# A hybrid decoder step on one Trainium2 core: the state-space stage shared out anew between GpSimd, VectorE and ScalarE

## Chip, core, metric

The kernel runs on one core of one Trainium2 chip. The metric is the device time of one execution in microseconds (us), a median over several executions. The engines are PE (TensorE matmuls; PEld is its weight load), DVE (VectorE), ACT (ScalarE), POOL (GpSimd) and SP (SyncE, which here only issues DMAs). They run side by side and meet at semaphores.

## What is computed

One layer for 256 prompt tokens and 8 x 4 sample tokens (T = 288), model width 1024, all in f32:

```python
xn = RMSNorm(x);  q, k, v, u = split(xn @ w_in)
a  = sliding_window_attention(QKnorm(q), QKnorm(k), v, sinks)   # window 128; the samples have caches
h_t = A h_{t-1} + B u_t;  y = Re(C h) + D u                     # S5: diagonal complex A, 32 groups x 64 states
s  = GLU(GELU(y) @ w_glu)
x  = x + concat[RMSNorm(a), RMSNorm(s)] @ w_out
x  = x + MoE(RMSNorm(x))                                        # top 4 of 32 experts, clamped SwiGLU
```

A is `exp(lambda * dt)`, one complex number per state: a magnitude `mag` and an angle with cosine and sine.

## The kernel before

Every engine has its own program, written out in order by hand; `wait_ge` on a semaphore is the only link between two engines, and an engine that waits holds up all that stands behind it in its program. The work up to about 210 us is the layer ahead of the experts: projection, attention and state space interleaved. From there to the end the 32 experts run, with weights streamed from HBM through two rings (`gu_ring`, `dn_ring`). SP issues the first loads of these rings when the GLU's matmuls are done (L436: `glu_done`), since the rings lie over the buffers of the stages before.

The state-space part is computed in chunks of L = 4 tokens. States lie as 16 tiles (ST) of 128 partitions. These steps are spoken of below:

- DVE computes the parameters (L1309 to L1348; the last are small copies `mag`, `p_tab`, `a_st`), then `row_product` four times (L1356 to L1369), which gives `W1c`, the input weights times powers of A. SP copies each of them to `W1` by DMA (L412 to L416). Then DVE scales the projected u into `uN` (L1374), which reads PSUM.
- `power(d)`, d = 0 to 3 (L1378 to L1389): V[d+1] = V[d] times A, from V[0] = C, which ACT placed at L1015. Two products over 128x1024 elements and two sums over 128x512 for each d. PE needs V in `kernels()` (first three powers) and in `outputs(j)` (all).
- `vv` (L1396), between power 2 and power 3: the mean squares for the norm of q and k. ACT turns it into `1/sqrt` (`rsqrt`, L1048), DVE then scales q and k (L1577, L1578), and then PE computes the attention scores, `score(0)` to `score(11)`. For each, DVE masks and takes the maximum (`masked_scores(n)`, L1517, reading PSUM); two PSUM banks alternate, so that PE's score n waits for DVE's n - 2.
- Tables: `powers` (L1398) multiplies up the cosine and sine of angles in `p_tab`, `e_tab`, `f_tab`; `start_tables` also gives `mag4`; `angle_table` (L1437) makes from them `E`, cosine and sine of 64 angles for each state. `E` lies over `uN`, so the table waits for ACT's `u_ready` (16 copies of `uN` into `U4`). `sample_start` and `skip_selector` are small.
- ACT computes `r_scan` (L1058, L1059), the factors of the scan, in 16 instructions, ahead of the softmax. `r_scan` lies over `xg`, which the projection reads, hence the wait for `proj_done` 6.
- PE's order: projection, two transposes of `W1c` around that of v, six scores, `kernels()` (the convolution within a chunk), `inputs(0)` (the states' inputs of tiles 0 to 7), six scores, transposes of the softmax's weights, `inputs(1)`, `values`, `outputs`.
- DVE's order after the q and k scaling: p tables, v copies, six masked scores with the e tables between them, maxima, f tables, `sample_start`, `skip_selector`, `skip_term`, `angle_table`, six masked scores, maxima, half of `toeplitz`, `recur(0)`, `recur(1)` (rotation by `E`, scan with `r_scan`, rotation back into `Hin`), then the output pieces.
- POOL has little: it clears `Tz` (L1927), to which ACT and DVE then copy the kernels (`toeplitz_block`), and at the end it issues the DMA of `h_last`.
- SP loads the first half of `w_out` (L421) at about 41 us, the buffer at W16 being free of the parameters by then.

The lines that set the old order of the powers and of `vv`:

```python
for d in range(L):
    power(d)
    if d == 2:
        dve.wait_ge(S("ms_ready"), 2)
        dve.wait_ge(S("vs_ready"), 5)
        X.tensor_tensor(vv[:], vv[:], wide(ms[:], 1, 5), ALU.add).then_inc(S("vv_ready"), 1)
```

Of the kernel before, what the change touches and what calls it, by code (L numbers as in the profile page):

```python
# [28 lines left out]
T = NP + NSAMP  # L29
# [43 lines left out]
def build(nc, a):  # L73
# [21 lines left out]
    s_p1 = sb("s_p1", [8, 2 * P], GU + 4096)  # L95
    pT = sb("pT", [42 * P], GU + 16384)
    s_s = sb("s_s", [2, SAMPLE_KEYS], GU + 40960)
    E = sb("E", [2, ST, PC], GU + 49408)
    yT = sb("yT", [CT, T], GU + 49408)
    uN = sb("uN", [CT, L, NC], GU + 49408)  # L100
    kT = sb("kT", [T], GU + 57600)
# [74 lines left out]
    w_r = sb("w_r", [KT, NE], o); o += 1024  # L176
    assert base + o <= nc.sbuf_usable_end, (base + o, nc.sbuf_usable_end)

    par = sb("par", [3, NPAR], W16)
    par_t = [sb(f"par_t{k}", [NPAR], W16 + 3 * sz(NPAR) + k * sz(NPAR)) for k in range(11)]  # L180

# [217 lines left out]
    @block.sync  # L399
    def _(sp):  # L400
        for h in range(2):
            sp.dma_start(xT[:, 4 * h:4 * h + 4, :], a["xT"][:, 4 * h:4 * h + 4, :]).then_inc(x_in[h], 16)
        for c in range(CT):
            sp.dma_start(w_in[:, c], a["w_in"][:, c]).then_inc(wu_in[c], 16)
        for c in range(3):
            sp.dma_start(w_in[:, 4 + 2 * c:6 + 2 * c], a["w_in"][:, 4 + 2 * c:6 + 2 * c]).then_inc(wq_in[c], 16)
        sp.dma_start(cacheK[:], a["cacheK"]).then_inc(S("cache_in"), 16)
        sp.dma_start(cacheV[:], a["cacheV"]).then_inc(S("cache_in"), 16)
        sp.dma_start(w_r[:], a["w_r"]).then_inc(S("late_in"), 16)
        sp.dma_start(b_gu[:], a["b_gu"]).then_inc(S("late_in"), 16)  # L410
        sp.dma_start(b_dn[:], a["b_dn"]).then_inc(S("late_in"), 16)
        for d in range(L):  # L412
            tau = L - 1 - d
            sp.wait_ge(S("w1c_ready"), d + 1)
            for j in range(4):
                sp.dma_start(W1[32 * tau:32 * tau + 32, j], W1c[32 * j:32 * j + 32, d]).then_inc(S("w1_in"), 16)  # L416
        sp.wait_ge(S("v_zero_ready"), 2)
        sp.dma_start(mask_p[:], a["mask_p"]).then_inc(S("mask_in"), 16)
        sp.dma_start(mask_s[:], a["mask_s"]).then_inc(S("mask_in"), 16)

        sp.dma_start(w_out[:], a["w_out"][:, 0:CT]).then_inc(S("wout_in"), 16)  # L421
        sp.wait_ge(S("qk_ready"), 2)
        sp.wait_ge(S("v_tok_ready"), 3)
        sp.wait_ge(S("v_ready"), 1)
        sp.dma_start(a["new_k"][:], kT[:, P:T]).then_inc(S("out_done"), 16)
        sp.dma_start(a["new_v"][:], vT[:, P:T]).then_inc(S("out_done"), 16)
        sp.wait_ge(S("cache_in"), 32)
        sp.dma_start(a["roll_k"][:], cacheK[:, :, NS:WIN]).then_inc(S("out_done"), 16)
        sp.dma_start(a["roll_v"][:], cacheV[NS:WIN]).then_inc(S("out_done"), 16)

        sp.wait_ge(S("x_ready"), 2)
        sp.dma_start(w_glu[:], a["w_glu"]).then_inc(S("wglu_in"), 16)
        sp.wait_ge(S("outA_done"), KT)
        sp.dma_start(w_out[:], a["w_out"][:, CT:2 * CT]).then_inc(S("wout_in"), 16)

        sp.wait_ge(S("glu_done"), 8)  # L436
        sp.wait_ge(S("out_done"), 64)
        load_first(sp)
        sp.wait_ge(S("sn_ready"), CT)
        sp.dma_start(entries[:], a["entries"]).then_inc(S("late_in"), 16)  # L440
        load_others(sp)

        sp.wait_ge(S("list_ready"), 1)
        n = sp.alloc_register("sp_items")
        x_reg = sp.alloc_register("sp_expert")
        sp.reg_load(n, flag[0:1, 0:1])
        with sp.If_cmp(n, 0, "IS_GT"):
            with sp.Fori(0, n) as j:
                sp.reg_load(x_reg, list_e[0:1, bass.ds(j, 1)])
                x = sp.snap(x_reg, min_val=0, max_val=NE - 1)  # L450
                for k in range(8):

                    sp.wait_ge(S("gu_used"), j * 8 + (8 * (NE - 1) + k + 1))
                    load_gu(sp, x, k)
                for c in range(4):
                    sp.wait_ge(S("dn_used"), j * 4 + (4 * (NE - 1) + c + 1))
                    load_dn(sp, x, c, 0)
        sp.wait_ge(S("result_ready"), 1)
        sp.dma_start(a["y"][:], xT[:]).then_inc(S("out_done"), 16)
        sp.wait_ge(S("out_done"), 16 * 5)  # L460
# [3 lines left out]
    def _(pe):  # L464
# [66 lines left out]
        def kernels():  # L531

            pe.wait_ge(S("v_tok_ready"), 3)
            pe.wait_ge(S("v_power"), L - 1)
            pe.wait_ge(S("bt_ready"), 2)
            for q in range(CT):
                for x in range(2):
                    for j in range(4):
                        last = mm(pb[7][32 * j:32 * j + 32, q * P:(q + 1) * P], bT[:, x, q, 32 * j:32 * j + 32],
                                  V[:, 4 * q + j, x, 0:L, :].rearrange("p d c -> p (d c)"), x == 0, x == 1,  # L540
                                  tile_position=(0, 32 * j))
            last.then_inc(S("k_ready"), 1)
# [106 lines left out]
            values(n)  # L649
        pe.wait_ge(S("tz_ready"), 16)  # L650
        pe.wait_ge(S("hin_ready"), 2)
        outputs(0)
        outputs(1)
        pe.wait_ge(S("a_part_ready"), 2)
# [318 lines left out]
    def _(act):  # L973
# [78 lines left out]
        act.wait_ge(S("qk_ready"), 1)  # L1052
        A(q_s[:].rearrange("p (i q) -> p i q", i=CT), qT[:, :, NP:T], ACT.Copy).then_inc(S("qs_ready"), 1)

        act.wait_ge(S("const_in"), 96)
        act.wait_ge(S("mag4_ready"), 1)
        act.wait_ge(S("proj_done"), 6)
        for t in range(ST):  # L1058
            last = A(r_scan[:, t], wide(scan_pat[:, 0:T:L], 1, 2), ACT.Copy, scale=mag4[:, t:t + 1])  # L1059
        last.then_inc(S("r_scan_ready"), 1)  # L1060

        def softmax_part(n):

            if n == 0:
# [231 lines left out]
    def _(dve):  # L1296
        X = nc.vector

        def link(ins):
            ordered(dve, "dve", ins)  # L1300
# [44 lines left out]
        X.tensor_copy(p_tab[:, 0, :, 0], cn[:, 0:ST])  # L1345
        X.tensor_copy(p_tab[:, 1, :, 0], sn[:, 0:ST])
        X.tensor_copy(a_st[:, 0], are[:, 0:ST])
        X.tensor_copy(a_st[:, 1], aim[:, 0:ST])  # L1348

        def z(ap):  # L1350
            return wide(ap[:, ST:].rearrange("p (c s) -> p c s", c=CT), 2, 2)
# [22 lines left out]
            X.tensor_tensor(uN[:, c].rearrange("p l c -> p c l"), pb[c][:, 0:T].rearrange("p (c l) -> p c l", l=L),  # L1374
                            r_mix[:].rearrange("p (c l) -> p c l", l=L), ALU.mult).then_inc(S("un_ready"), 1)
        X.tensor_scalar(ms[:], ms[:], EPS, None, ALU.mult).then_inc(S("ms_ready"), 1)

        def power(d):  # L1378

            if d == 0:  # L1380
                dve.wait_ge(S("v_zero_ready"), 2)
            else:
                dve.wait_ge(S("v_power"), d)
            o1 = c1[:].rearrange("p t x c -> p (t x c)").rearrange("p (t x c) -> p t x c", t=ST, x=2)
            o2 = c2[:].rearrange("p t x c -> p (t x c)").rearrange("p (t x c) -> p t x c", t=ST, x=2)
            X.tensor_tensor(o1, V[:, :, :, d], wide(wide(a_st[:, 0], 2, 2), 3, 32), ALU.mult)
            link(X.tensor_tensor(o2, V[:, :, :, d], wide(wide(a_st[:, 1], 2, 2), 3, 32), ALU.mult))
            X.tensor_tensor(V[:, :, 0, d + 1], o1[:, :, 0], o2[:, :, 1], ALU.add)
            X.tensor_tensor(V[:, :, 1, d + 1], o1[:, :, 1], o2[:, :, 0], ALU.subtract).then_inc(S("v_power"), 1)  # L1389

        for d in range(L):
            power(d)
            if d == 2:
                dve.wait_ge(S("ms_ready"), 2)
                dve.wait_ge(S("vs_ready"), 5)
                X.tensor_tensor(vv[:], vv[:], wide(ms[:], 1, 5), ALU.add).then_inc(S("vv_ready"), 1)  # L1396

        def powers(tab, first, m, n):  # L1398

# [35 lines left out]
            link(X.tensor_tensor(a_h0[:, :, 1], o1[:, :, 1], o2[:, :, 0], ALU.add))  # L1435

        def angle_table():  # L1437

            dve.wait_ge(S("u_ready"), 16)

            def grid8(ap):
                return ap.rearrange("p t (a b) -> p t a b", a=8)
# [125 lines left out]
        def gelu_end(c):  # L1568
# [2 lines left out]
            X.scalar_tensor_tensor(out=yT[:, c], in0=gelu_tmp(c), scalar=1.0, in1=yT[:, c], op0=ALU.add,  # L1571
                                   op1=ALU.mult).then_inc(S("gelu_ready"), 1)

        dve.wait_ge(S("proj_done"), 6)
        X.tensor_tensor(vT[:], pb[6][:, 0:T], r_mix[:], ALU.mult).then_inc(S("v_ready"), 1)
        dve.wait_ge(S("rq_ready"), 1)
        X.tensor_tensor(qT[:], qT[:], vv[:, 0:CT], ALU.mult).then_inc(S("qk_ready"), 1)  # L1577
        X.tensor_tensor(kT[:], kT[:], vv[:, CT], ALU.mult).then_inc(S("qk_ready"), 1)  # L1578
        powers(p_tab, 0, 1, 1)
        powers(p_tab, 1, 1, 1)  # L1580
        start_tables()
        dve.wait_ge(S("v_turned"), 3)
        for t, (f, n) in enumerate(TT):
            X.tensor_copy(v_tok[0:n, t], pb[7][0:n, t * P:(t + 1) * P]).then_inc(S("v_tok_ready"), 1)
        for n in range(6):
            masked_scores(n)
            if n == 0:
                powers(e_tab, 1, 1, 1)
            if n == 1:
                powers(e_tab, 1, 2, 2)  # L1590
            if n == 2:
                powers(e_tab, 1, 4, 4)
        maxima_prompt()
        middle_tables()
        powers(f_tab, 1, 1, 1)
        powers(f_tab, 1, 2, 2)
        powers(f_tab, 1, 4, 3)
        sample_start()
        skip_selector()
        skip_term()  # L1600
        angle_table()
        for n in range(6, 12):
            masked_scores(n)
            if n == 8:
# [316 lines left out]
    @block.gpsimd  # L1921
    def _(pool):
        G = nc.gpsimd

        pool.wait_ge(S("w1_in"), 16 * 4 * L)
        pool.wait_ge(S("bt_ready"), 2)
        G.memset(Tz[:], 0.0).then_inc(S("tz_zero"), 1)  # L1927
        pool.wait_ge(S("hlast_ready"), 2)
        pool.dma_start(a["h_last"][:], h_last[:]).then_inc(S("h_out"), 16)
        pool.wait_ge(S("h_out"), 16)  # L1930
# [122 lines left out]
```

## Time and profile before

| | us |
|---|---|
| median of three runs (lowest, highest) | 1184.35 (1181.93, 1188.05) |
| the profiled execution, whole | 1182.35 |
| its span, first to last instruction | 1180.6 |
| PE busy in the span | 1058.0 (90%) |
| DVE busy | 409.9 (35%) |
| ACT busy | 204.3 (17%) |
| POOL busy | 2.7 (0%) |
| mean granted PE clock | 0.969 of full speed |

Shares of busy time are averages over stages of very different kinds: the experts take five sixths of the span, while the change lies in the stretch from 22 to 136 us. A line of instructions in order of time gives the start, the duration, engine, line, operation, what is written and read, the shape, and in brackets the idle time of the engine just before and who ended it. A line that ends in "x4" merges four instructions.

### The profile page before, as it was taken

Reading aid. Unit: us, or ns where it says so; the run is one execution under the profiler, and the core shown is the slowest. Engines: PE = TensorE matmul, PEld = TensorE weight load, DVE = VectorE, ACT = ScalarE, POOL = GpSimd, SP = SyncE. Lnnn points to the kernel's source line nnn. Section 1 sums busy time; section 2 is a strip of 40 time slices with the busy share of each in tenths; the row PEclk is TensorE's granted clock in tenths of the full one; section 3 lists DMA queues with packets and bytes.
Section 4 is the critical chain, followed back from the end, with each engine's and each line's share of the span. In section 5 each row is a group of like instructions: output and inputs, shape, how many; then the busy total and the mean of one; then the engine's idle time right before and its main releaser. Section 6 shows DMA issues by size and latency. Waiting matters only on the chain.

```text
span 1180.6 us, 16987 instructions
## 1 busy us (share of the span) xinstructions
PE 1058.0 (90%) x6413; PEld 449.1 (38%) x6413; DVE 409.9 (35%) x879; ACT 204.3 (17%) x429; POOL 2.7 (0%) x6
## 2 busy tenths in 40 slices
PE   6978889999998799889987998879999999999997
PEld 5755767333233223322332233223333333333332
DVE  6898423423132313231322122223333333222223
ACT  3285423011011111111111111101111111111111
POOL 0000000000000000000000000000000000000000
PEclk9966899699999999999999999999999999999999
DMA  9411039689999999999999999999999999999991
GB/s 356 152 41 72 6 148 423 253 333 422 421 401 421 420 421 421 421 419 421 421 421 420 421 421 421 421 420 421 421 421 422 422 422 421 422 422 422 422 389 50
DMA packets 62382, 425.40 MB, mean 360 GB/s; under 512 B 8148, under 2 KB 9812, under 8 KB 12272
## 3 DMA queue, kind: packets, MB, share of 16 engines
q1 hardware_dynamic: 60544, 422.23, 86.9%
q10 hardware_dynamic: 1728, 2.11, 0.5%
q8 instruction: 49, 0.80, 0.3%
q0 software_dynamic: 48, 0.15, 0.0%
q14 instruction: 13, 0.11, 0.0%
HBM read 419.86 MB, written 2.51 MB: 358 GB/s over the span
## 4 chain that ended last, share of the span: by engine, by line
PE 79%; DVE 9%; DMA 5%; issue 4%; ACT 2%; SPq 1%; ACTq 1%; DVEq 0%
PE banks L466 74%; DMA gu_ring<-w_gu_dram 5%; DVE xT L1778 2%; DVE raw L1732 1%; PE banks L763 1%; PE banks L801 1%; ACT gath L1179 1%; SPq L319 1%; PE banks L854 1%; DVE hT L1749 1%; DVE hl L1744 1%; PE banks L808 0%; ACT raw_s L1223 0%; PE banks L861 0%; DVE Tz L373 0%
## 5 line engine op out<-in xcount | busy, mean ns | idle before, releaser
L466 PE MATMUL banks<-gu_ring,xe 128*64 128x512 f32 x1472 | 340.6, 605 | 5.5 <-DMA gu_ring<-w_gu_dram 4.6
L1778 DVE TENSOR_TENSOR xT<-xT,banks 128x576 f32<-128x576 f32 x132 | 93.8, 750 | 501.9 <-PE banks L466 501.9
L466 PEld LDWEIGHTS banks<-gu_ring,xe 128*64 128x64 f32 x1472 | 99.7, 138 | 210.2 <-issue 196.1
L466 PE MATMUL banks<-dn_ring,hT 128*64 128x512 f32 x736 | 164.8, 596 | 3.0 <-DVE hT L1749 3.0
L466 PE MATMUL banks<-gu_ring,xe_s 128*32 128x512 f32 x832 | 102.8, 599 | 13.1 <-issue 10.1
L466 PEld LDWEIGHTS banks<-dn_ring,hT 128*64 128x64 f32 x736 | 50.1, 137 | 98.2 <-issue 93.0
L466 PE MATMUL banks<-gT,ye 64*128 64x288 f32 x368 | 60.5, 439 | 13.7 <-DVE xT L1778 13.1
L466 PE MATMUL banks<-x_tok,oh 96*64 96x512 f32 x288 | 69.7, 620 | 1.2 <-DVE oh L1703 1.2
L1194 ACT ACTIVATE raw<-banks 128x512 f32<-128x512 f32 x23 | 13.7, 597 | 313.0 <-PE banks L466 313.0
L1732 DVE COPY raw<-banks 128x512 f32<-128x512 f32 x23 | 15.9, 691 | 114.4 <-PE banks L466 114.4
L466 PE MATMUL banks<-dn_ring,hT_s 128*32 128x256 f32 x832 | 49.2, 381 | 2.7 <-ACT xe_s L1213 2.7
L466 PEld LDWEIGHTS banks<-gu_ring,xe_s 128*32 128x32 f32 x832 | 21.0, 109 | 77.2 <-issue 68.9
L466 PEld LDWEIGHTS banks<-gT,ye 64*128 64x128 f32 x368 | 30.0, 185 | 52.0 <-DVE xT L1778 30.4
L1203 ACT ACTIVATE ye<-banks 128x512 f32<-128x512 f32 x23 | 13.7, 597 | 164.9 <-PE banks L466 164.9
L466 PE MATMUL banks<-xg,w_in 128*128 128x288 f32 x160 | 39.8, 406 | 0.0
L466 PEld LDWEIGHTS banks<-dn_ring,hT_s 128*32 128x32 f32 x832 | 25.2, 110 | 28.2 <-issue 14.3
L801 PE MATMUL banks<-ident,raw 128*128 128x128 f32 x184 | 30.2, 286 | 4.9 <-DVE raw L1732 4.9
L466 PEld LDWEIGHTS banks<-xg,w_in 128*128 128x128 f32 x160 | 30.4, 190 | 8.4
L466 PE MATMUL banks<-gT_s,ye_s 32*128 32x288 f32 x208 | 20.0, 453 | 13.6 <-DVE xT L1778 13.6
L466 PEld LDWEIGHTS banks<-x_tok,oh 96*64 96x64 f32 x288 | 19.2, 140 | 33.8 <-issue 33.8
L801 PEld LDWEIGHTS banks<-ident,raw 128*128 128x128 f32 x184 | 19.2, 140 | 29.1 <-issue 18.8
L763 PE MATMUL banks<-ident,gath 128*128 128x128 f32 x96 | 16.2, 293 | 13.9 <-ACT gath L1179 13.9
(337 smaller groups left out, 871.8 us busy)
## 6 DMA issues: line engine op xcount, KB each, us to landing
gu_ring<-w_gu_dram SPq DMA_DIRECT2D x256, 1024.0 KB, 23.0
dn_ring<-w_dn_dram SPq DMA_DIRECT2D x128, 1024.0 KB, 21.2
w_out<-w_out_dram SPq DMA_DIRECT2D x2, 2048.0 KB, 7.8
w_in<-w_in_dram SPq DMA_DIRECT2D x3, 1024.0 KB, 15.9
w_in<-w_in_dram SPq DMA_DIRECT2D x4, 512.0 KB, 9.4
W<-W1c SPq DMA_DIRECT2D x16, 128.0 KB, 2.3
w_glu<-w_glu_dram SPq DMA_DIRECT2D x1, 2048.0 KB, 8.5
xT<-xT_dram SPq DMA_DIRECT2D x2, 576.0 KB, 5.3
```

Source lines behind the costliest of these rows:

```text
L319: sp.dma_start(gu_ring[k][:], a["w_gu"][bass.ds(x, 1), k].rearrange("o p f -> (o p) f")).then_inc(gu_in[k], 16)
L466: return nc.tensor.matmul(out, lhsT, rhs, start=start, stop=stop, **kw)
L763: last = pe.transpose(pb[6][:, c * P:(c + 1) * P], gath[:, c * P:(c + 1) * P], ident[:])
L801: last = pe.transpose(pb[2 + part][:, c * P:(c + 1) * P], raw[:, part, c * P:(c + 1) * P], ident[:])
L854: last = pe.transpose(pb[7][0:n, t * MT:(t + 1) * MT], goh[0:MT, t, 0:n], ident[0:MT, 0:MT])
L1179: A(gath[:], pb[5][:], ACT.Copy).then_inc(S("gath_ready"), 1)
L1194: A(raw[:, 0], pb[0][:], ACT.Copy).then_inc(S("g_copied"), 1)
L1203: A(ye[:], pb[4][:], ACT.Copy, scale=0.5).then_inc(S("ye_ready"), 1)
L1732: X.tensor_copy(raw[:, 1], pb[1][:]).then_inc(S("l_copied"), 1)
L1744: X.scalar_tensor_tensor(out=hl[:], in0=hl[:], scalar=1.0, in1=hg[:], op0=ALU.add, op1=ALU.mult).then_inc(S("h_step"), 1)
L1749: X.scalar_tensor_tensor(out=hT[:], in0=th[:], scalar=1.0, in1=hl[:], op0=ALU.add, op1=ALU.mult).then_inc(S("h_ready"), 1)
L1778: X.tensor_tensor(two, two, pair[(1, 3)[n % 2]].rearrange("p (h f) -> p h f", h=2)[:, :, 0:T], ALU.add).then_inc(S("acc_done"), 1)
```

## The change

`power` leaves VectorE. GpSimd does the same four instructions for each d, into buffers of its own (`o1_g`, `o2_g`, behind `w_in`), starting when `a_st` and V[0] are there; `v_power` now counts four per power. GpSimd then also makes `r_scan`, in two instructions of 128x1152 elements, in place of ACT's sixteen; only then follows its clearing of `Tz`. VectorE does all tables (p, e, f, `skip_selector`, `sample_start`, `angle_table`) right behind `uN`, and after them `vv`. `E` moves from over `uN` to W16, so that the wait for `u_ready` goes; since `w_out`'s first half is loaded to W16 too, its load moves in SP's queue behind the load of `w_glu` and a wait for `hlast_ready` 2 (the end of `recur(1)`). VectorE waits for all powers before `masked_scores(6)`, PE before `outputs(0)`.

```diff
+    E = sb("E", [2, ST, PC], W16)
-        sp.dma_start(w_out[:], a["w_out"][:, 0:CT]).then_inc(S("wout_in"), 16)
...
         sp.dma_start(w_glu[:], a["w_glu"]).then_inc(S("wglu_in"), 16)
+        sp.wait_ge(S("hlast_ready"), 2)
+        sp.dma_start(w_out[:], a["w_out"][:, 0:CT]).then_inc(S("wout_in"), 16)
...
-            pe.wait_ge(S("v_power"), L - 1)
+            pe.wait_ge(S("v_power"), 4 * (L - 1))
...
+        pe.wait_ge(S("v_power"), 4 * L)
         outputs(0)
...
-        for t in range(ST):
-            last = A(r_scan[:, t], wide(scan_pat[:, 0:T:L], 1, 2), ACT.Copy, scale=mag4[:, t:t + 1])
-        last.then_inc(S("r_scan_ready"), 1)
...
-        for d in range(L):
-            power(d)
-            if d == 2:
...
-            dve.wait_ge(S("u_ready"), 16)
...
+        powers(p_tab, 0, 1, 1)
+        powers(p_tab, 1, 1, 1)
+        start_tables()
+        powers(e_tab, 1, 1, 1)
+        powers(e_tab, 1, 2, 2)
+        powers(e_tab, 1, 4, 4)
+        middle_tables()
+        powers(f_tab, 1, 1, 1)
+        powers(f_tab, 1, 2, 2)
+        powers(f_tab, 1, 4, 3)
+        dve.wait_ge(S("const_in"), 96)
+        skip_selector()
+        sample_start()
+        angle_table()
+        dve.wait_ge(S("ms_ready"), 2)
+        dve.wait_ge(S("vs_ready"), 5)
+        X.tensor_tensor(vv[:], vv[:], wide(ms[:], 1, 5), ALU.add).then_inc(S("vv_ready"), 1)
         dve.wait_ge(S("proj_done"), 6)
...
         maxima_prompt()
...
         skip_term()
-        angle_table()
+        dve.wait_ge(S("v_power"), 4 * L)
...
+        pool.wait_ge(S("v_zero_ready"), 2)
+        pool.wait_ge(S("par_dve"), 3)
+        for d in range(L):
+            if d:
+                pool.wait_ge(S("v_power"), 4 * d)
+            G.tensor_tensor(o1_g[:], V[:, :, :, d], wide(wide(a_st[:, 0], 2, 2), 3, 32), ALU.mult).then_inc(S("v_power"), 1)
+            G.tensor_tensor(o2_g[:], V[:, :, :, d], wide(wide(a_st[:, 1], 2, 2), 3, 32), ALU.mult).then_inc(S("v_power"), 1)
+            pool.wait_ge(S("v_power"), 4 * d + 2)
+            G.tensor_tensor(V[:, :, 0, d + 1], o1_g[:, :, 0], o2_g[:, :, 1], ALU.add).then_inc(S("v_power"), 1)
+            G.tensor_tensor(V[:, :, 1, d + 1], o1_g[:, :, 1], o2_g[:, :, 0], ALU.subtract).then_inc(S("v_power"), 1)
+
+        pool.wait_ge(S("const_in"), 96)
+        pool.wait_ge(S("mag4_ready"), 1)
+        pool.wait_ge(S("proj_done"), 6)
+        for x in range(2):
+            last = G.tensor_tensor(r_scan[:, :, x], wide(scan_pat[:, 0:T:L], 1, ST), wide(mag4[:], 2, NC), ALU.mult)
+        last.then_inc(S("r_scan_ready"), 1)
         pool.wait_ge(S("w1_in"), 16 * 4 * L)
```

## Rows read from the trace of the kernel before

**Rows 1.** Page, part 2: GB/s moved in each of 40 slices.

```profile
GB/s 356 152 41 72 6 148 423 253 333 422 421 401 421 420 421 421 421 419 421 421 421 420 421 421 421 421 420 421 421 421 422 422 422 421 422 422 422 422 389 50
```

**Rows 2.** Chain that ended last, in order of time: start, duration, what.

```profile
54.51 1.66 DVE vv L1396
...
101.41 2.57 DVE G_rot L1475
...
104.40 2.24 ACT s_s L1084 x2
```

**Rows 3.** VectorE by stretches: from:to, length, busy (instructions), PE clock, DMA, GB/s.

```profile
22.62:38.05 15.43, 15.15 (x27) 1.00 0.78 221
38.05:40.25 2.20, 2.20 (x5) 1.00 0.49 110
```

**Rows 4.** The same view, six stretches of tables: first, last and sum.

```profile
61.68:64.59 2.91, 2.70 (x17) 0.50 0.02 6
...
79.47:86.51 7.04, 6.97 (x7) 0.80 0.00 1
sum 17.01, DVE 16.15; mean DVE 2.69
```

**Rows 5.** In order of time: GpSimd's one large instruction, VectorE beside it and later.

```profile
62.70 1.80 POOL L1927 MEMSET Tz<- 128x2048 f32 x1 [62.27 <-ACT bT L1045]
...
63.24 0.17 DVE L1414 TENSOR_TENSOR mag<-mag 128x16 f32<-128x16 f32 x1
...
63.42 1.13 DVE L1419 COPY e_tab<-p_tab 128x32 f32<-128x32 f32 x1
...
74.48 0.19 DVE L1423 COPY f_tab<-e_tab 128x32 f32<-128x32 f32 x1
```

**Rows 6.** VectorE by line and shape: busy us, mean ns, idle before.

```profile
L1386 DVE TENSOR_TENSOR c<-V,a_st 128x1024 f32<-128x1024 f32 x4 | 4.9, 1219 | 0.1
...
L1388 DVE TENSOR_TENSOR V<-c,c 128x512 f32<-128x512 f32 x4 | 2.8, 692 | 0.1
...
L1323 DVE TENSOR_TENSOR par_t<-par_t,par_t 128x272 f32<-128x272 f32 x1 | 0.4, 443 | 0.0
...
L1322 DVE TENSOR_SCALAR par_t<-par_t 128x272 f32<-128x272 f32 x1 | 0.3, 302 | 0.0
```

**Rows 7.** PE in order of time.

```profile
61.87 3.10 PE L466 MATMUL banks<-kT,qT 64*128 64x128 f32 x16
66.16 6.83 PE L466 MATMUL banks<-kT,qT 64*128 64x256 f32 x16 [1.19 <-DVE st_mx L1536]
72.92 3.64 PE L466 MATMUL banks<-V,bT 128*32 128x128 f32 x64
76.48 3.99 PE L466 MATMUL banks<-U,W 128*128 128x72 f32 x32
80.41 1.98 PE L466 MATMUL banks<-cacheK,q_s 64*128 64x512 f32 x4
...
135.73 18.75 PE L466 MATMUL banks<-aT,w_out 128*128 128x288 f32 x64 [3.34 <-issue]
```

**Rows 8.** VectorE in order of time.

```profile
86.51 0.69 DVE L1536 CUSTOM_DVE_ANT_0 s_s<-banks,mask_s 128x512 f32<-128x512 f32 x1
...
97.50 1.22 DVE L1467 TENSOR_TENSOR c<-banks,E 128x1024 f32<-128x1024 f32 x1
...
118.88 0.22 DVE L1489 COPY h_last<-G_rot 128x128 f32<-128x128 f32 x1
```

**Rows 9.** ACT in order of time.

```profile
70.11 7.19 ACT L1059 ACTIVATE r_scan<-scan_pat,mag 128x144 f32<-128x144 f32 x16
...
84.32 3.56 ACT L373 ACTIVATE Tz<-banks 32x512 f32<-32x512 f32 x8
88.54 5.64 ACT L1084 ACTIVATE s_p<-s_p,st_sum 128x128 f32<-128x128 f32 x16 [0.66 <-DVE st_sum L1515]
```

**Rows 10.** Page, part 6: a DMA issue, KB, median us to landing.

```profile
w_out<-w_out_dram SPq DMA_DIRECT2D x2, 2048.0 KB, 7.8
```

More of the change, by code:

```diff
@@ L97, in build @@
     s_s = sb("s_s", [2, SAMPLE_KEYS], GU + 40960)
-    E = sb("E", [2, ST, PC], GU + 49408)
+    o1_g = sb("o1_g", [ST, 2, 32], GU + 40960)
+    o2_g = sb("o2_g", [ST, 2, 32], GU + 40960 + 4096)
     yT = sb("yT", [CT, T], GU + 49408)
@@ L1053, in _ @@
         A(q_s[:].rearrange("p (i q) -> p i q", i=CT), qT[:, :, NP:T], ACT.Copy).then_inc(S("qs_ready"), 1)
-        act.wait_ge(S("const_in"), 96)
-        act.wait_ge(S("mag4_ready"), 1)
-        act.wait_ge(S("proj_done"), 6)
-        for t in range(ST):
-            last = A(r_scan[:, t], wide(scan_pat[:, 0:T:L], 1, 2), ACT.Copy, scale=mag4[:, t:t + 1])
-        last.then_inc(S("r_scan_ready"), 1)
         def softmax_part(n):
@@ L1347, in _ @@
         X.tensor_copy(a_st[:, 0], are[:, 0:ST])
-        X.tensor_copy(a_st[:, 1], aim[:, 0:ST])
+        X.tensor_copy(a_st[:, 1], aim[:, 0:ST]).then_inc(S("par_dve"), 1)
         def z(ap):
@@ L1376, in _ @@
         X.tensor_scalar(ms[:], ms[:], EPS, None, ALU.mult).then_inc(S("ms_ready"), 1)
[L1378 to L1389, printed above, removed]
-        for d in range(L):
-            power(d)
-            if d == 2:
-                dve.wait_ge(S("ms_ready"), 2)
-                dve.wait_ge(S("vs_ready"), 5)
-                X.tensor_tensor(vv[:], vv[:], wide(ms[:], 1, 5), ALU.add).then_inc(S("vv_ready"), 1)
         def powers(tab, first, m, n):
@@ L1578, in _ @@
         X.tensor_tensor(kT[:], kT[:], vv[:, CT], ALU.mult).then_inc(S("qk_ready"), 1)
-        powers(p_tab, 0, 1, 1)
-        powers(p_tab, 1, 1, 1)
-        start_tables()
         dve.wait_ge(S("v_turned"), 3)
@@ L1586, in _ @@
             masked_scores(n)
[L1587 to L1592, printed above, removed]
-        maxima_prompt()
[L1594 to L1599, printed above, removed]
+        maxima_prompt()
         skip_term()
-        angle_table()
+        dve.wait_ge(S("v_power"), 4 * L)
         for n in range(6, 12):
```

## The prediction

> **What bounds the kernel now.** I read the slices of the page first, to see where time can be won at all. The experts run with the DMA engines at about 421 GB/s in slice after slice [rows 1], and their first loads are issued when the GLU is done; so what happens ahead of them moves the end one for one, and nothing in the change touches the experts themselves. Next the chain of waits in the stretch from 40 to 110 us. It leaves the projection at `vv` on VectorE, runs mostly through VectorE to the scan of `recur(0)`, and from there over ACT's weights of the sample scores to PE [rows 2]. So VectorE sets this stretch: in it VectorE is busy in nearly all of the time (stretches of tables, 16.15 of 17.01 us) [rows 4]. Third, VectorE's instructions in order of time, to see which of them lie ahead of `vv` and which behind it, and who waits for them.
>
> I measure in two steps: when `vv` starts (t; 54.51 before [rows 2]), and how long from `vv` to `recur(0)` (97.50 before [rows 8], so t + 43.0).
>
> **From `vv` to `recur(0)`: the gain.** Behind `vv` the tables go. Before, PE began its scores at 61.87, 7.4 after `vv` began; some 0.4 of this was power 3 holding up the scaling of q, so take t + 7.0. Two scores take 3.10, four 6.83, `kernels()` 3.64, `inputs(0)` 3.99, one score against the cache 1.98 / 2 [rows 7]: 18.55 together if PE runs without a break, and VectorE, freed of the tables, gives the banks back in time. So `masked_scores(6)` can start at t + 25.6. Before it started at 86.51 [rows 8], t + 32.0. That is 6.4 us won; from there to `recur(0)` nothing on VectorE changes. ACT's sixteen `r_scan` instructions (7.19 us) go from in front of the softmax [rows 9]; ACT then has the maxima to wait for, at about t + 18, ends its first softmax at about t + 25 and stays no later, against VectorE, than now. PE's granted clock was 0.50 in the score stretch [rows 4], its 1.2 GHz level; if it rises sooner, `kernels()` could be up to 1.8 us shorter. I leave that for the range.
>
> **Before `vv`: the loss without contention.** VectorE ends `uN` and `ms` at 40.25 [rows 3]. The four powers that followed leave; the moved tables come: six stretches of 17.01 us [rows 4]. In this sum is one copy of 1.13 us whose twin takes 0.19 [rows 5]; where the clearing of `Tz` isn't beside it, 0.94 goes. So `vv` starts at 40.25 + 16.1 = 56.35. Before it waited for ACT until 54.51, so t is 1.8 later. Gain so far: 6.4 - 1.8 = 4.6 us, and 1182.35 - 4.6 = 1177.7.
>
> **What GpSimd costs itself.** It starts at about 22.7, when `a_st` is copied, and does 4 x (2 x 1024 + 2 x 512) = 12288 elements per partition for the powers and 2 x 1152 = 2304 for `r_scan`. No row has a tensor-tensor instruction on GpSimd. The nearest: its clearing of 2048 elements in 1.80 us, 0.88 ns for an element of one stream [rows 5]. A product reads two streams and writes one. Lower bound, all three at the price of one: 12.8 us in all. Upper end, three in turn at 2.64 ns: 38.5. Two in turn, 1.76 ns: 25.7. Nothing in the rows says whether the write hides beside the reads; I take the middle of the last two, 2.2 ns: 27.0 for the powers and 5.1 for `r_scan`, 32.1 in all. (VectorE's rows give 1.22 us for 1024 and 0.69 for 512 [rows 6], so GpSimd would be about twice as slow.) By itself that would be harmless: the powers would be done at about 50, and PE wants the third at t + 16.9 = 73; `r_scan` would be done at about 61, against the scan at 101 now [rows 2].
>
> The Trainium skill, GPSIMD Engine Reference, section "Elementwise — side-by-side cycle accounting", gives 4497 ns for a tensor-tensor add of 2048 f32 elements on GpSimd against 2293 on VectorE. By it the two pieces are an estimated 32.0 us, the value taken here; this trace agrees for VectorE (1.22 us for 1024) and has nothing for GpSimd.
>
> **What GpSimd costs VectorE.** Here the forecast is decided. While GpSimd cleared `Tz` (62.70 to 64.50), VectorE's copy at 63.42 took 1.13 us and ended with the clearing, while its twin takes 0.19; a tensor-tensor instruction in the same time kept its 0.17 [rows 5]. So the two engines share a way to memory, and one holds it for a whole instruction. Which instructions of VectorE need it? One with a single operand takes 302 ns for 272 elements, one with two operands 443 [rows 6]: it moves about twice as many elements in a time, so it uses a second way for the same tensor, while the instruction with two operands needs that second way to read its second operand. GpSimd's clearing only writes, so it couldn't collide with that read. GpSimd's new products read. From this I infer that they and VectorE's instructions with two operands in SBUF shut each other out, for the whole of an instruction. That is an inference; no row shows the pair.
>
> From 22.62 VectorE runs such instructions back to back: 24 in the row products (15.43 us) and then the tables (16.1); only `uN` (2.20 us) reads PSUM [rows 3, 4]. There is a short gap at every semaphore link, and GpSimd, waiting, takes the way there. Whether they alternate or GpSimd gets two in a row, all 18 instructions of GpSimd fall ahead of `vv`, and VectorE stands still for their 32.1 us, less what runs beside `uN`, 2.2: 29.9. Then t = 86 and `recur(0)` begins some 25 us later than before. The chain behind it keeps its length. Sum: 1182.35 - 4.6 + 29.9 = **1207.7**, on the profiled execution's own 1182.35; the median shown is 2.0 higher, which I leave for the range. With 1.76 ns it is 1201, with 2.64 ns 1214, and at the lowest bound (12.8 - 2.2) 1188.
>
> The Trainium skill says it outright: SBUF — State Buffer, section "SBUF: two separate sides", states that VectorE with two SBUF inputs and a GpSimd instruction that reads SBUF lock each other out, whichever starts first, for the whole instruction. It speaks against this change; the trace agrees as far as it goes (copy held, tensor-tensor beside a mere write not held). By it the sum is the one above, without it that of the second rival.
>
> **Other edits.** The load of `w_out` goes behind that of `w_glu` and the end of `recur(1)`, at 118.88 now [rows 8]. It lands 7.8 us later [rows 10], about 127, and PE needs it at 135.73 [rows 7]; both shift alike, cover 8 us, the `outputs` matmuls. Behind it in SP's queue is only the second `w_out` load, which waits for the first one's use anyway. VectorE's new wait for all powers before `masked_scores(6)`, with all masked scores and `recur` queued behind it, and PE's before `kernels()` and `outputs(0)` cost nothing while GpSimd is done before t + 16.9, as it is in the sum. The clearing of `Tz` now stands behind the powers and `r_scan`; ACT needs it at about t + 25. The later row products also delay the DMAs of `W1`; `skip_selector` waits for them, but about 8 us after the last one's issue.
>
> **Rivals.**
>
> First, VectorE keeps the way: if its next instruction asks before GpSimd is let in, the links notwithstanding, GpSimd stands until VectorE reads PSUM or waits. Then t stays at 56.4, and GpSimd has done perhaps three of its sixteen instructions by t + 6.4 = 63, when the masked scores (PSUM) begin. The other 22 us of powers end at 85, `r_scan` at 90, `Tz` is clear at 92. ACT's copies to `Tz` then start 7.7 later than 84.32, its weights follow [rows 9], and the sample weights, at 104.40 in the chain [rows 2], start about 4 later: 1182.35 + 4.3, about 1187. For it: VectorE is busy for 15.15 of 15.43 us of the row products [rows 3], so its gaps are short. Against it: the copy at 63.42 shows a waiting engine only, not who wins.
>
> Second, which ends on the other side: two instructions that read two operands don't shut each other out. Then GpSimd holds up only the single-operand instructions that meet it, `ms` (L1376) and the copy L1419, each by up to one product (2.25 us), together about 2.3. Then 1182.35 - 4.6 + 2.3 = 1180, with 1177 to 1182 as its range. It decides where all hold-ups on VectorE stay under 4.6 us. For it: the 0.17 us row beside the clearing. Against it: the clearing doesn't read.
>
> **How the numbers follow.** A change of 0.5%, 5.9 us, is about what a measurement can tell here: faster means under 1178.4, slower over 1190.3. The forecast (1200 to 1215) has 0.66; more than that, by a slower GpSimd, 0.04; VectorE keeps the way (about 1187) 0.13; no lock-out 0.17. The range 1185 to 1217 holds the first and third, 0.79. Faster: part of the last, 0.07. Same: the rest of it, 0.10, and 0.09 of 1187. Slower: 0.74.
>
> **What would show it.** In the changed kernel's rows: the instructions of the row products (0.68 us now) lengthened by the time of a GpSimd product, or gaps of that size between them; `vv` near 86; GpSimd's 128x1024 products at 2 to 3 us each. If the row products keep 15.4 us while GpSimd computes beside them, the lock-out is wrong, and the time is near 1180. If `vv` starts at 56 and GpSimd's last power ends near 85, the first rival holds. If GpSimd needs under 1 us for a product of 1024, my price is wrong, and the time is near 1188.

## The result and the profile after

The change makes the kernel slower: 1200.87 us (1194.99 to 1206.01) against 1183.92 before (1181.93 to 1188.05), a ratio of 1.0141 with a 95% interval of 1.0104 to 1.0178. In a later run of the same kernel (`e6_after_again`, below) it was 1203.44, with a ratio of 1.0193 (1.0151 to 1.0235). The profiled execution took 1206.01 us, its span is 1204.2, its mean granted PE clock 0.957.

The busy times of the engines after, from the first part of the page, in us, with the share of the span and the instructions:

```profile
PE 1063.0 (88%) x6413; PEld 453.7 (38%) x6413; DVE 421.6 (35%) x863; ACT 197.4 (16%) x413; POOL 39.1 (3%) x24
```

VectorE has lost the four powers and is nonetheless 11.7 us longer busy than before (409.9). An instruction that stands still counts as busy; so the next view has to be the single instructions. GpSimd after, in order of time (start, duration, engine, line, operation, what is written and read, shape; in brackets the idle time before and who ended it):

```profile
23.30 2.20 POOL L1907 TENSOR_TENSOR o_g<-V,a_st 128x1024 f32<-128x1024 f32 x1 [22.86 <-DVE a_st L1345]
25.46 2.35 POOL L1908 TENSOR_TENSOR o_g<-V,a_st 128x1024 f32<-128x1024 f32 x1
27.88 1.59 POOL L1910 TENSOR_TENSOR V<-o_g 128x512 f32<-128x512 f32 x1
29.43 1.71 POOL L1911 TENSOR_TENSOR V<-o_g 128x512 f32<-128x512 f32 x1
...
53.32 1.71 POOL L1911 TENSOR_TENSOR V<-o_g 128x512 f32<-128x512 f32 x1
64.11 5.16 POOL L1917 TENSOR_TENSOR r_scan<-scan_pat,mag 128x1152 f32<-128x1152 f32 x2 [9.08 <-DVE mag L1391]
```

VectorE beside it, in order of time:

```profile
23.05 0.69 DVE L1355 TENSOR_TENSOR W1c<-b_raw,par_t 128x512 f32<-128x512 f32 x1
23.65 2.39 DVE L1356 TENSOR_TENSOR bb_tmp<-b_raw,par_t 128x512 f32<-128x512 f32 x1
25.97 2.38 DVE L1357 TENSOR_TENSOR W1c<-b_raw,par_t 128x512 f32<-128x512 f32 x1
28.27 1.75 DVE L1358 TENSOR_TENSOR bb_tmp<-b_raw,par_t 128x512 f32<-128x512 f32 x1
30.05 1.64 DVE L1359 TENSOR_TENSOR W1c<-W1c,bb_tmp 128x512 f32<-128x512 f32 x1
...
53.94 1.64 DVE L1359 TENSOR_TENSOR W1c<-W1c,bb_tmp 128x512 f32<-128x512 f32 x1
55.51 0.68 DVE L1360 TENSOR_TENSOR W1c<-W1c,bb_tmp 128x512 f32<-128x512 f32 x1
...
64.20 2.58 DVE L1382 TENSOR_TENSOR t<-e_tab 128x32 f32<-128x32 f32 x1
66.70 2.65 DVE L1383 TENSOR_TENSOR t<-e_tab 128x32 f32<-128x32 f32 x1
69.39 0.19 DVE L1385 TENSOR_TENSOR e_tab<-t,t 128x16 f32<-128x16 f32 x1
...
83.20 1.66 DVE L1565 TENSOR_TENSOR vv<-vv,ms 128x1440 f32<-128x1440 f32 x1
...
108.45 0.69 DVE L1511 CUSTOM_DVE_ANT_0 s_s<-banks,mask_s 128x512 f32<-128x512 f32 x1 [5.15 <-PE banks L469]
...
118.62 1.23 DVE L1442 TENSOR_TENSOR c<-banks,E 128x1024 f32<-128x1024 f32 x1
```

Read the two lists side by side. VectorE's first product takes 0.69 us, alone. From GpSimd's first product on, the engines take turns, one instruction each: VectorE's of 0.69 grow to 2.39 and 2.38 beside GpSimd's products and to 1.75 and 1.64 beside its sums. After GpSimd's last power (53.32 + 1.71 = 55.03) they are at 0.68 again. At 64.20 it happens once more: two table instructions of 32 elements, 0.2 us each otherwise, wait out the two halves of `r_scan`.

VectorE by stretches (length, busy with the number of instructions, PE clock, DMA share, GB/s):

```profile
23.05:60.08 37.03, 36.75 (x27) 1.00 0.32 90
60.08:62.20 2.12, 2.12 (x5) 1.00 0.43 95
```

The same work took 15.43 us before [rows 3]: the row products are 21.6 longer, and `uN`, beside which GpSimd does nothing, is as before (2.12 against 2.20). `vv` starts at 83.20 instead of 54.51, `masked_scores(6)` at 108.45 instead of 86.51, `recur(0)` at 118.62 instead of 97.50 [rows 2, 8].

The last rows of after are PE's, in order of time, and SP's first loads of the experts:

```profile
140.03 0.41 PE L469 MATMUL banks<-U,Tz 128*128 128x72 f32 x2 [1.30 <-issue]
...
147.94 1.06 PE L469 MATMUL banks<-r_scan,V 128*128 128x72 f32 x4
148.79 3.71 PE L469 MATMUL banks<-pT,ones 128*128 128x288 f32 x8
...
154.52 0.61 PE L469 MATMUL banks<-r_scan,V 128*128 128x72 f32 x4
...
161.15 17.95 PE L469 MATMUL banks<-aT,w_out 128*128 128x288 f32 x64 [3.34 <-issue]
```

```profile
194.65 4.13 SPq L330 DMA_DIRECT2D gu_ring<-w_gu_dram  x8
```

Four matmuls of one shape took 1.06 at 147.94 and 0.61 at 154.52: the granted clock was at its lower level (1.2 GHz) for part of `outputs` (it is 0.58 from 140 to 150 us, by stretches). Right before, PE stood idle for 1.30 us: `outputs` waits for what `recur(1)` writes into `Hin`, and VectorE's last instruction of that ended at 139.93. `outputs` takes 17.8 us here, from 140.03 to 157.81, against 12.9 before, so 4.9 are added to the 21.1 that `recur(0)` is late. How much of it is left varies from execution to execution, as the runs below show.

### The profile page after: what moved, and what is told of

Its sections match the earlier page's. It is cut to its first block, busy times and chain, and to the rows that moved or that the text cites. A ratio compares the mean times of both kernels' runs of the same rounds, so it can differ in the third digit from the quotient of the medians.

```text
span 1204.2 us, 16971 instructions
## 1 busy us (share of the span) xinstructions
PE 1063.0 (88%) x6413; PEld 453.7 (38%) x6413; DVE 421.6 (35%) x863; ACT 197.4 (16%) x413; POOL 39.1 (3%) x24
## 4 chain that ended last, share of the span: by engine, by line
PE 75%; DVE 12%; DMA 4%; ACT 4%; issue 4%; ACTq 1%; SPq 1%; DVEq 0%
PE banks L469 70%; DMA gu_ring<-w_gu_dram 4%; DVE xT L1755 2%; DVE raw L1709 1%; PE banks L767 1%; PE banks L805 1%; ACT gath L1176 1%; PE banks L858 1%; DVE bb_tmp L1356 1%; DVE W1c L1357 1%; ACT s_p L1069 1%; DVE hl L1721 1%; DVE hT L1726 1%; DVE bb_tmp L1358 1%; SPq L321 1%
## 5 line engine op out<-in xcount | busy, mean ns | idle before, releaser
L469 PE MATMUL banks<-gu_ring,xe 128*64 128x512 f32 x1472 | 344.1, 610 | 5.7 <-DMA gu_ring<-w_gu_dram 5.0
L469 PEld LDWEIGHTS banks<-gu_ring,xe_s 128*32 128x32 f32 x832 | 21.6, 110 | 72.9 <-issue 70.3
L469 PEld LDWEIGHTS banks<-x_tok,oh 96*64 96x64 f32 x288 | 18.9, 137 | 32.8 <-issue 32.8
L805 PEld LDWEIGHTS banks<-ident,raw 128*128 128x128 f32 x184 | 19.2, 140 | 29.1 <-issue 18.8
```

What stands on the lines that cost most here:

```text
L469: return nc.tensor.matmul(out, lhsT, rhs, start=start, stop=stop, **kw)
L805: last = pe.transpose(pb[2 + part][:, c * P:(c + 1) * P], raw[:, part, c * P:(c + 1) * P], ident[:])
```

## The experiments

One table first, since all runs are read by it; each value is one row of a profiled execution, and "loads" is SP's first issue of `gu_ring`, from which the experts follow:

| kernel | `vv` | `recur(0)` | loads | end of span |
|---|---|---|---|---|
| before | 54.51 | 97.50 | 170.03 | 1180.6 |
| after | 83.20 | 118.62 | 194.65 | 1204.2 |
| `e6_after_again` | 83.07 | 116.69 | 188.94 | 1198.9 |
| `e1_write_only` | 57.04 | 92.46 | 167.97 | 1178.5 |
| `e2_vector_all` | 71.41 | 106.85 | 178.97 | 1189.0 |
| `e3_scan_act` | 78.20 | 113.62 | 185.77 | 1195.7 |
| `e4_one_read` | 70.70 | 103.99 | 175.67 | 1180.9 |
| `e5_psum_beside` | 55.17 | 92.22 | 164.17 | 1171.9 |

From `recur(0)` to the loads it is 71.7 to 72.5 us in six of the eight, and 76.0 and 75.5 in after and `e1_write_only`. From the loads to the end it is 1010 within 1 us in six, 1005.2 and 1007.7 in `e4_one_read` and `e5_psum_beside`. So what happens ahead of `recur(0)` is passed on to the end one for one, but for up to 5 us in either part. In the first part this is the clock in `outputs`, which is at its lower level in one profile of after and not in the other; for the second part no kernel was profiled twice with and without it, and the cause stays open. That is why I read the edits by `vv` and `recur(0)`, and the times by medians. Runs e1 to e4 have a median of 1181.59 for the kernel before beside them, e5 and e6 of 1181.29.

### `e1_write_only`: GpSimd beside VectorE without reading

My theory: GpSimd's reading shuts VectorE out. The rival: the new order and the new waits cost the time, whoever computes. All waits and the order stay; GpSimd's 18 instructions write the same places and read nothing.

```diff
-            G.tensor_tensor(o1_g[:], V[:, :, :, d], wide(wide(a_st[:, 0], 2, 2), 3, 32), ALU.mult).then_inc(S("v_power"), 1)
+            G.memset(o1_g[:], 0.25).then_inc(S("v_power"), 1)
 (likewise o2_g, both halves of V[:, :, :, d + 1], and r_scan)
```

> The changed kernel, with GpSimd's 16 instructions of the powers and 2 of r_scan replaced by clearings of the same output (it leaves out the powers and the scan factors). They write and read nothing from SBUF. Lock-out theory: VectorE's two-operand instructions don't collide with a writer, so the row products take 15.4 to 15.7 us again (37.0 in the changed kernel), vv starts at 57, and the gain behind vv shows: 1176 to 1180. Rival (the new order of the tables ahead of vv, and the new waits, are the loss, whatever GpSimd does): the row products may shrink but the time stays at 1195 or more.

Measured: 1176.21 us, ratio 0.9945 (0.9912 to 0.9978). GpSimd, then VectorE, then PE's first matmuls of `outputs`, in order of time:

```profile
23.43 0.95 POOL L1907 MEMSET o_g<- 128x1024 f32 x1 [23.01 <-DVE a_st L1345]
```

```profile
23.22 0.69 DVE L1355 TENSOR_TENSOR W1c<-b_raw,par_t 128x512 f32<-128x512 f32 x1
23.82 0.68 DVE L1356 TENSOR_TENSOR bb_tmp<-b_raw,par_t 128x512 f32<-128x512 f32 x1
...
38.66 2.15 DVE L1371 TENSOR_TENSOR uN<-banks,r_mix 128x288 f32<-128x288 f32 x4
...
57.04 1.66 DVE L1565 TENSOR_TENSOR vv<-vv,ms 128x1440 f32<-128x1440 f32 x1
...
92.46 1.23 DVE L1442 TENSOR_TENSOR c<-banks,E 128x1024 f32<-128x1024 f32 x1
```

```profile
113.86 0.41 PE L469 MATMUL banks<-U,Tz 128*128 128x72 f32 x2 [1.49 <-issue]
```

VectorE's products keep their 0.69 us beside GpSimd's writes, and the row products end at 38.66, after 15.4 us, as before; `vv` is at 57.04, and `recur(0)` 5.0 us ahead of before. The rival falls: order and waits are worth 5 us of gain, and the loss goes with GpSimd's reading. The row of PE belongs to the clock, which comes up again below.

### `e4_one_read`: is it the second operand?

GpSimd's powers become copies, one stream read instead of two, with all waits as they were and `r_scan` as in the change.

```diff
-            G.tensor_tensor(o1_g[:], V[:, :, :, d], wide(wide(a_st[:, 0], 2, 2), 3, 32), ALU.mult).then_inc(S("v_power"), 1)
+            G.tensor_copy(o1_g[:], V[:, :, :, d]).then_inc(S("v_power"), 1)
 (likewise o2_g and both halves of V[:, :, :, d + 1])
```

> The changed kernel with GpSimd's powers replaced by copies of the same shapes, which read one stream (the powers are left out; r_scan stays). Lock-out theory, if any read of GpSimd shuts out VectorE's second operand: copies of 1024 take about 1 us, the row products take about 15.4 + 8 to 11 us, vv near 71, 1186 to 1192. If only two-operand instructions of GpSimd lock: row products 15.4, vv near 62, 1181 to 1184.

Measured: 1189.59 us (1182.71 to 1196.15; the profiled execution is the shortest of eight), ratio 1.0066 (1.0028 to 1.0103). GpSimd and VectorE in order of time:

```profile
23.10 1.34 POOL L1907 COPY o_g<-V 128x1024 f32<-128x1024 f32 x1 [22.67 <-DVE a_st L1345]
24.39 1.50 POOL L1908 COPY o_g<-V 128x1024 f32<-128x1024 f32 x1
25.95 0.95 POOL L1910 COPY V<-o_g 128x512 f32<-128x512 f32 x1
```

```profile
22.87 0.69 DVE L1355 TENSOR_TENSOR W1c<-b_raw,par_t 128x512 f32<-128x512 f32 x1
23.47 1.52 DVE L1356 TENSOR_TENSOR bb_tmp<-b_raw,par_t 128x512 f32<-128x512 f32 x1
...
47.70 2.15 DVE L1371 TENSOR_TENSOR uN<-banks,r_mix 128x288 f32<-128x288 f32 x4
```

One stream is enough: VectorE's product beside a copy takes 1.52 instead of 0.69, and the row products 24.8 us, 9.4 more than before. From this kernel to after, the lock-out grows with the length of GpSimd's instruction; that it is a copy makes no difference.

### `e2_vector_all` and `e3_scan_act`: each part by itself

`e3_scan_act` gives `r_scan` back to ACT and leaves the powers on GpSimd; `e2_vector_all` gives back both, the powers to VectorE ahead of the tables, and keeps the tables where the change puts them.

```diff
 (e3_scan_act: ACT, behind the copy of q_s, with the three waits of the kernel before; GpSimd's two instructions go)
+        for t in range(ST):
+            last = A(r_scan[:, t], wide(scan_pat[:, 0:T:L], 1, 2), ACT.Copy, scale=mag4[:, t:t + 1])
 (e2_vector_all: this too, and GpSimd's four powers move to VectorE)
+            X.tensor_tensor(o1_g[:], V[:, :, :, d], wide(wide(a_st[:, 0], 2, 2), 3, 32), ALU.mult).then_inc(S("v_power"), 1)
```

> The changed kernel with r_scan alone back on ACT (16 instructions ahead of the softmax). Lock-out theory: the two table instructions at 64 us that took 2.6 each take 0.2, vv starts at 78.3 instead of 83.2; ACT starts its softmax 2 to 3 us later against vv. Net 2 to 4 us below the changed kernel: 1197 to 1199. Rival (r_scan on GpSimd lies in slack and saves ACT 7 us): 1201 to 1206.

> The changed kernel with the four powers back on VectorE (ahead of the tables) and r_scan back on ACT; the tables stay early. GpSimd only clears Tz. Lock-out theory: vv starts at 40.3 + 14.9 + 16.1 = 71.3, earlier than the 83.2 with GpSimd's help, and the time is 1190 to 1196, below the changed kernel's 1201 though VectorE does 14.9 us more. Rival (taking the powers off VectorE is worth their 14.9 us, the loss is elsewhere): vv at 98, time near 1216.

Measured: `e3_scan_act` 1197.91 us, 1.0140 (1.0098 to 1.0182); `e2_vector_all` 1190.77, 1.0082 (1.0055 to 1.0109). VectorE of `e3_scan_act` in order of time, and its ACT:

```profile
64.00 0.22 DVE L1389 TENSOR_TENSOR t<-e_tab 128x32 f32<-128x32 f32 x1
...
78.20 1.66 DVE L1572 TENSOR_TENSOR vv<-vv,ms 128x1440 f32<-128x1440 f32 x1
```

```profile
90.75 7.18 ACT L1063 ACTIVATE r_scan<-scan_pat,mag 128x144 f32<-128x144 f32 x16
```

VectorE of `e2_vector_all`, the same view:

```profile
71.41 1.66 DVE L1581 TENSOR_TENSOR vv<-vv,ms 128x1440 f32<-128x1440 f32 x1
```

By the starts of `vv`, against 57.04 where nothing is held up: `r_scan` on GpSimd costs 83.20 - 78.20 = 5.0 us, about its own length (5.16). On ACT it costs nothing up to `recur(0)`: from `vv` it is 35.42 us in after, in `e3_scan_act` and in `e1_write_only`, and 35.44 in `e2_vector_all`. Behind that it costs 1.0: `outputs` begins 57.8 us after `vv` in the two kernels with `r_scan` on ACT and 56.8 in after and `e1_write_only`. The powers on GpSimd cost VectorE 78.20 - 57.04 = 21.2 us; when VectorE computes them itself, they cost it 71.41 - 57.04 = 14.4. (The row products of `e1_write_only` began 0.4 us later than those of the other two, so both figures are that much low.) That is the case in one line: the help takes longer than the work.

### `e5_psum_beside`: GpSimd's work put beside reads of PSUM

If the lock-out is between two engines that both read SBUF, GpSimd may compute as long as it likes beside VectorE's masked scores, whose large operand is in PSUM. The kernel before, with GpSimd's help at another place: it works out the table `E` (six instructions of 1024 elements, `angle_table`, the last of the six stretches of [rows 4]) while VectorE does scores 6 to 11; the p tables fill VectorE's wait before `vv`, and the f tables stand between the first masked scores.

```diff
-        angle_table()
 (POOL, behind the clearing of Tz)
+        pool.wait_ge(S("u_ready"), 16)
+        pool.wait_ge(S("neg_ready"), 1)
+        G.tensor_tensor(grid8(E[:, 0]), slow(0), fast(0), ALU.mult).then_inc(S("tz_zero"), 1)
 (three more products of this kind)
+        pool.wait_ge(S("tz_zero"), 5)
+        G.tensor_tensor(grid8(E[:, 0]), grid8(E[:, 0]), o1, ALU.subtract).then_inc(S("tz_zero"), 1)
+        G.tensor_tensor(grid8(E[:, 1]), grid8(E[:, 1]), o2, ALU.add).then_inc(S("tz_zero"), 1)
 (VectorE, between power(2) and vv)
+                powers(p_tab, 0, 1, 1)
+                powers(p_tab, 1, 1, 1)
+                start_tables()
+                skip_selector()
 (sample_start behind the v copies, middle_tables and f tables between the first masked scores;
 5 of ACT's 16 r_scan instructions ahead of place_b(1); VectorE waits for tz_zero 7 ahead of recur(0))
```

> Built on the kernel before: powers stay on VectorE. The p tables and skip_selector go into VectorE's 3.1 us wait ahead of vv, the f tables between the masked scores, and GpSimd computes the angle table E (six products and sums of 1024) from about 74 us on, while VectorE reads PSUM (masked scores, toeplitz); 5 of ACT's 16 r_scan instructions go into a wait of ACT. Lock-out theory: VectorE's instructions that read PSUM and one SBUF operand keep their length beside GpSimd, GpSimd's instructions take 2.2 to 2.4 each, E is done by 89, recur(0) starts at 92 to 94 (97.5 before), and the time is 3 to 6 below before. Rival (GpSimd slows VectorE whatever VectorE reads): the masked scores of 0.69 take 2 to 3 each, and the time is 5 or more above before.

Measured: 1175.02 us, ratio 0.9937 (0.9915 to 0.9959): faster than both kernels. GpSimd in order of time, its first product and its two sums:

```profile
75.15 2.00 POOL L1947 TENSOR_TENSOR E<-f_tab,e_tab 128x1024 f32<-128x1024 f32 x1 [9.99 <-DVE st_neg L1544]
...
83.13 2.35 POOL L1952 TENSOR_TENSOR E<-E,c 128x1024 f32<-128x1024 f32 x1
85.44 2.35 POOL L1953 TENSOR_TENSOR E<-E,c 128x1024 f32<-128x1024 f32 x1
```

VectorE in order of time, in the same stretch:

```profile
55.17 1.66 DVE L1581 TENSOR_TENSOR vv<-vv,ms 128x1440 f32<-128x1440 f32 x1 [0.89 <-ACT vv L1021]
...
75.55 0.30 DVE L1498 TENSOR_TENSOR banks<-banks,d_sel 128x128 f32<-128x128 f32 x1 [0.55 <-PE banks L466]
80.28 0.69 DVE L1533 CUSTOM_DVE_ANT_0 s_s<-banks,mask_s 128x512 f32<-128x512 f32 x1 [4.43 <-PE banks L466]
...
83.91 0.69 DVE L1533 CUSTOM_DVE_ANT_0 s_s<-banks,mask_s 128x512 f32<-128x512 f32 x1
...
84.95 0.55 DVE L1551 TENSOR_TENSOR st_neg<-st_mx,cols 128x2 f32<-128x2 f32 x1
85.54 2.27 DVE L1552 TENSOR_TENSOR st_snk<-cols,st_neg 128x2 f32<-128x2 f32 x1
...
92.22 1.22 DVE L1464 TENSOR_TENSOR c<-banks,E 128x1024 f32<-128x1024 f32 x1
```

The masked scores keep their 0.69 us while GpSimd reads and writes SBUF beside them, and so does `skip_term` its 0.30 (75.55), a tensor-tensor instruction like those of the row products, but with one operand and the result in PSUM. The only two that are held up are two tiny instructions with both operands in SBUF, at 84.95 and 85.54; the second, of two elements, takes 2.27. `recur(0)` starts at 92.22, 5.3 us ahead of before, and the medians differ by 6.3. How much of this is GpSimd's share no run shows: the p tables, which now fill an idle stretch of VectorE, and the five early `r_scan` instructions were moved in the same run.

### `e6_after_again`: how firm the after kernel's own figures are

No edit.

> The changed kernel once more, for a second profile. vv at 83 and recur(0) at 118 to 119 again in any case. The first profile had PE at half the granted clock for some 10 us in the outputs; if that varies from run to run, this one may show outputs at full clock and a time near 1195 to 1201; if it belongs to the change, the same stretch is slow again and the time is 1200 to 1206.

Measured: 1203.44 us, 1.0193 (1.0151 to 1.0235); the profiled execution 1200.7. VectorE, PE and SP in order of time:

```profile
83.07 1.66 DVE L1565 TENSOR_TENSOR vv<-vv,ms 128x1440 f32<-128x1440 f32 x1
...
116.69 1.22 DVE L1442 TENSOR_TENSOR c<-banks,E 128x1024 f32<-128x1024 f32 x1
```

```profile
144.57 2.15 PE L469 MATMUL banks<-pT,ones 128*128 128x288 f32 x8
```

```profile
188.94 3.96 SPq L330 DMA_DIRECT2D gu_ring<-w_gu_dram  x8
```

`vv` repeats within 0.13 us, so the lock-out is the same each time. `recur(0)` is 1.9 earlier, and the loads 5.7, for `outputs` ran at the full clock here (8 matmuls of `ones`, in its middle, took 2.15 us here and before, 3.71 in the first profile). The fall of the clock comes with PE's wait: of the eight profiles, PE stood idle ahead of `outputs` for 1.30 us in the first of after and for 1.49 in `e1_write_only`, and in these two alone the clock fell within `outputs`; it was idle for 0.69 in `e5_psum_beside` and went straight on in the other five. The moved load of `w_out` alone doesn't do it: it ran beside `outputs` here too, at 181 GB/s, and the clock stayed. That the idle time is the cause is likely, but not shown, as no run was made for it. Of the +24.6 us by which the loads are late in the first profile, 18.9 are there in both.

## Why the prediction was right, point by point

It said 1207.7 us, slower by the lock-out, in a range of 1185 to 1217; the median is 1200.87, in the second run 1203.44, and the profiled execution, on whose footing the sum was made, 1206.01. Against the medians of before these are 17.0 and 22.2 us more, where 25.3 were forecast. The mechanism is the one forecast; sizes were off in both directions.

**The bound.** That VectorE sets the stretch up to `recur(0)`, and that a delay there is passed on to the end: right, by the table (about 72 us to the loads and 1010 from there, with the exceptions named there).

**The gain behind `vv`**, 6.4 us: measured 43.0 - 35.4 = 7.6. `masked_scores(6)` starts 25.25 us after `vv` (108.45 - 83.20; 25.6 forecast). In that, two errors nearly cancel: PE began its scores 6.35 us after `vv` and not 7.0, since power 3 had held up the scaling of q by more than I took, and `inputs(0)` took 4.39 and not 3.99. The further 0.8 comes after it, where I had said nothing would change: from there to `recur(0)` it is 10.2 instead of 11.0, for VectorE waits 0.73 us for PE's next score where it waited 1.47. In `e6_after_again` it is 33.6 from `vv`: `kernels()` takes 3.26 instead of 3.64 us, `inputs(0)` 3.79 instead of 4.39 and the second score against the cache 1.98 instead of 2.81, 1.8 together, which is what I had left to the range for PE's clock, though for `kernels()` alone. That without `r_scan` ACT would be no earlier against VectorE was said, and up to `recur(0)` `e3_scan_act` shows it; the 1.0 us behind it was not in the sum.

**Without contention** I put `vv` at 56.35 and the time at 1177.7. `e1_write_only` has 57.04 (its row products began 0.6 later than those of before) and a median of 1176.21. Right.

**GpSimd's price**, 2.2 ns an element: the two halves of `r_scan` take 5.16 us (5.1 forecast), the sums of 1024 in `e5_psum_beside` 2.35 each, 2.29 ns an element; the products there, which nothing holds up and whose operands are repeated, 2.00 each, 1.95 ns. So the price was right for sums and, if the powers' products cost what these do, 0.2 us too high for each of them.

**The lock-out**, 29.9 us: this is the term that was mis-sized. Measured, it is 21.6 in the row products and 4.9 in the tables (21.0 from the end of `uN` at 62.20 to `vv`, against the 16.1 forecast), 26.5 in all. The working: I took 27.0 for the powers. By the unhindered rows of `e5_psum_beside` they are an estimated 25.4 (8 products of 2.00, 8 sums of half of 2.35), so 1.6 of the difference is the price. The other 3.8 is that VectorE stands still for less than GpSimd computes, by the same estimate 0.24 us for each of 16 instructions; I take it that beginning and end of two instructions overlap, which no row shows by itself. Against that stand 2.2 that I had taken off for `uN`; nothing of GpSimd's ran beside it, since the last power was done at 55.03 and `r_scan` waited for `mag4` until 64.11. I had looked at `uN` as a pause in VectorE's demand, and not asked whether GpSimd would have anything to do then. 5.4 + 0.2 - 2.2 = 3.4, the whole difference. With it `vv` would have been forecast at 82.9 (56.35 + 26.5); it was at 83.20.

The Trainium skill, SBUF — State Buffer, section "SBUF: two separate sides", has the rule: of an instruction of VectorE with two inputs in SBUF and a GpSimd instruction that reads SBUF, the one that starts first holds the ports they share for its whole length, and the other waits. These runs agree in who is held up (VectorE's 0.69 us become 2.39 beside a product and 1.52 beside a copy; they stay 0.69 where VectorE reads PSUM, and the row products stay at 15.4 us beside mere writes), and all but in the length, of which an estimated 0.24 us per instruction overlaps.

**The clock** was missing. The range had 1.8 us for a faster `kernels()`, and nothing for `outputs` falling to the lower level. In the first profile it cost 4.9 us, in the second nothing. So the sum's nearness to 1206.01 is partly luck: `recur(0)` was forecast 25.3 us later (29.9 - 4.6) and came 21.1 later in the one profile and 19.2 in the other; the first made up for it by its slow `outputs`. The lock-out doesn't bring the fall about: `e1_write_only`, whose `vv` is at 57, shows it too (75.5 us from `recur(0)` to the loads). In both PE had waited for `recur(1)` right before.

**Other edits.** `w_out` landed in time: PE's idle before it is 3.34, as before [rows 7], so its 8 us of cover held. GpSimd was done with the powers 28 us ahead of `vv`, so the waits for them cost nothing.

**The rivals.** VectorE keeps the way: false; the turns are strictly one and one, and GpSimd was never starved. No lock-out: false, by the 2.39 beside the first product and by `e1_write_only` against after (57.04 and 83.20 with the same order and the same waits).

## What to carry to other kernels

Before work is given to GpSimd, look at what VectorE does in that very stretch: beside instructions with two operands in SBUF, each GpSimd instruction that reads SBUF cost VectorE nearly its own length here, and since GpSimd took 2.00 to 2.35 us for 1024 elements where VectorE took 1.22, the help cost more (21.2 us) than the work saved (14.4). Beside instructions that read PSUM six such instructions held up only two tiny ones, and the kernel with them there was faster (ratio 0.9937, with other pieces moved in the same run). Count GpSimd's instructions that fall on such a stretch and their time, not VectorE's work in it: a VectorE instruction of two elements waited 2.27 us.

## What the hardware showed that I had not expected

- The turns are fair and fixed: one instruction of each engine, for all 16 of GpSimd's, although VectorE asks every 0.7 us and GpSimd every 2. I had left open who would win.
- GpSimd's instructions grow as well: sums of 512 take 1.59 and 1.71 us in after, where half of the 2.35 for 1024 would be an estimated 1.18. Part of GpSimd's 39.1 us of busy time is waiting.
- One read stream on GpSimd is enough to lock VectorE's two-operand instructions out; with none they run on: 24.8 us of row products beside 16 copies, 15.4 beside 16 mere writes.
- Products of GpSimd whose operands are repeated along the row take 2.00 us for 1024 elements, sums of two whole tiles 2.35.
- The granted clock of one and the same stretch was at either level from execution to execution: `outputs` took 17.8 us in one profile of after, and its middle part ran 2.15 instead of 3.71 us in the next. It fell to the lower level in two profiles of eight, those in which PE had stood idle for 1.30 and 1.49 us right before.
